# S5 outputs computed with inputs and states as 32-column stationary strips and turned back one block later; input and output weights of a block in two buffers

## The chip, the cores and the metric

The kernel runs on the eight cores of one Trainium2 chip. Every core computes its own window of 192 tokens (W) and nothing is exchanged between cores. The metric is the device time in microseconds of the slowest core, as a median over runs. The profile is one execution, read on the slowest core (core 3).

Engines are named as in the profile: PE is TensorE's matmul, PEld its weight load, DVE is VectorE, ACT is ScalarE, POOL is GpSimd, SP is SyncE (here it only issues DMA transfers and waits).

## The reference, cut to what matters

One layer of a bidirectional backbone. The part around the change is the S5 branch: 64 groups (G) of 16 channels, each a complex linear recurrence with 64 states, run forward and backward over the tokens.

```
def s5_direction(u, h0_re, h0_im, a_re, a_im, log_dt, b_re, b_im, c_re, c_im, reverse):
    a_bar = exp(lam * dt)
    b_bar = ((a_bar - 1) / lam)[..., None] * complex(b_re, b_im)
    bu = einsum('blgp,gnp->blgn', u, b_bar)
    hs = associative_scan(h_i = a_bar * h_(i-1) + bu_i, reverse=reverse)
    y = einsum('blgn,gpn->blgp', hs.real, c_re) - einsum('blgn,gpn->blgp', hs.imag, c_im)

y_s = gelu(y_f + y_r + s5_d * u)
```

After it come a gated unit, two branch projections, the output projection and a channel mixer (the kernel's last phase).

## The kernel before, in words

The program has four phases, each a set of five instruction streams (one per engine) with explicit semaphores, and an end of phase on which all engines meet: input, attention heads, S5 (`phase_s5`) and the tail (`phase_tail`).

`phase_s5` works through 16 blocks (N_BLOCKS, NB) of four groups (GB); with two directions that is eight group-directions (DG) per block. Eight tokens (L5) are taken together, so a window is 24 chunk columns (NCW). After a start-up, all engines run a loop over the block b, each in its own written order:

- PE: `chunk_inputs(b+1)` (L1892, eight products into `x`, from inputs `u` and weights `w1`), `outputs(b-1)`, `kernel_rows(b+1)` (L1879, eight products whose stationary operand has 32 columns, so that four strips of the array work side by side), `turn_weights(b+2)` (L1866, eight transposes). `outputs` first waits until the last outputs were read (`s_yr`), does one or two columns of a modulation product (L300) that shares PSUM bank 7 with the outputs, and then for each group one product with the Toeplitz block `m` (L1910) and two with the output weights `cc` (L1914); these are stationary, 128 columns, and the inputs and states, 24 columns, move.
- ACT: the `decay` of block b, swaps of re and im (L1965, L1966), `own_inputs(b+1)`, `rows(b)` (L1961), `weights(b+1)` (L1954, PSUM to `w1`), `signs(b+2)`, more swaps; the last is that of `pq`.
- DVE: products and sums of the context (L2077 to L2080), the chunk inputs (L2086 to L2088), `states(b-1)` (L2040), `take_outputs(b-2)` (L2046, PSUM to `y_block`), `input_tables(b+2)` (L1713, L2033), then the edge, `join(b)` (L2052), the scan (L2112) and `pq` (L2115).
- POOL: `scaled_weights(b)` (L1819 to L1825), `input_weights` of the imaginary part (L1713), `output_weights(b-1)` (L1842, L1844).
- SP: `load_table(b+4)`, `load_weights(b+4)` (L1733), `load_inputs(b+3)`, modulation weights, `toeplitz(b+1)`, `store_outputs(b-2)` (L1742). `toeplitz` waits for `join`, stores `k_rows` to memory, waits for it to land and issues four loads of `m`. So the store of block b-2's outputs stands in SP's queue behind `join(b+1)`.

`take_outputs(b)` writes one of two buffers, so it waits until the store of block b-2 has landed (`s_yo`). The tail starts when all outputs are stored. The loads of input and output weights have one buffer `bc`, and `load_weights(b)` waits for the last reads of block b-1 on POOL (`s_bs`) and ACT (`s_cs`). A change of column order between time and chunk (`back`, a negative step) is made on the moving operand of `outputs`.

Of the kernel before, what the change touches and what calls it, by code (L numbers as in the profile page):

```python
# [16 lines left out]
ALU = mybir.AluOpType  # L17
# [1623 lines left out]

ADA_FIRST = 6
GATES = 2 * KT
T_RING = 6
# [3 lines left out]
def phase_s5(K):  # L1648
    nc = K.nc
    with ExitStack() as st:  # L1650
        f = lambda name, shape: K.sb(name, shape, stack=st)
        bc = f("bc_block", [P, 4, DG, P_S5])
        bs = f("b_scaled", [P, BS_RING, 2, DG, P_S5])
# [16 lines left out]
        decay = f("scan_decay", [P, DG, POS5])  # L1670
        pq, psw, h = f("pq", [P, 2, DG, NCW]), f("p_swapped", [P, DG, NCW]), f("h_block", [P, DG, NCW])
        fin, h0 = f("s5_first", [P, 2, G_S5]), f("h0", [P, 2, G_S5])
# [4 lines left out]
        turned = bank[:, 5:7, :].rearrange("p b (g c) -> p (b g) c", c=P)  # L1677
        y_ps = bank[:, 7, 0:GB * NCW].rearrange("p (n c) -> p n c", c=NCW)
        rows_ps = bank[:, 4, 0:KS * P_S5]
        mod_ps = bank[:, 7, GB * NCW:GB * NCW + N_ADA]  # L1680
        s_t = [K.sem(f"s5_t_{i}") for i in range(T_RING)]
        s_h0, s_gate = K.sem("s5_h0_in"), K.sem("gate_read")
        gate_ps = lambda j: bank[:, j % GB, 0:W]
        q0 = K.place["ga", 0]
        s_bc, s_m, s_yo = K.sem("s5_bc"), [K.sem(f"s5_m_in_{i}") for i in range(M_RING)], [K.sem(f"s5_y_out_{i}") for i in range(2)]
        s_u = [K.sem(f"s5_u_{i}") for i in range(U_RING)]
# [20 lines left out]
        with nc.Block() as block:  # L1707
# [10 lines left out]
            def _(sync):  # L1718
# [10 lines left out]
                def load_weights(b):  # L1729
                    if b:  # L1730
                        sync.wait_ge(s_bs, b)
                        sync.wait_ge(s_cs, b)
                    sync.dma_start(bc[:, :, :, :], K.i["s5_bc"][b]).then_inc(s_bc, 16)  # L1733

                def load_inputs(b):
                    if b >= U_RING:
                        sync.wait_ge(s_yr, b - U_RING + 1)
                    sync.dma_start(u[:, b % U_RING, :, 1:1 + NU5], K.scratch_u[b].rearrange("t p g c -> (t p) g c")).then_inc(s_u[b % U_RING], 16)
# [5 lines left out]
                def toeplitz(b):  # L1744

                    sync.wait_ge(s_kj, b + 1)
                    sync.dma_start(K.scratch_k[b].rearrange("g p k c -> (g p) k c"), ks[:, :, :]).then_inc(s_kd, 16)
                    sync.wait_ge(s_kd, 16 * (b + 1))
                    if b >= M_RING:
                        sync.wait_ge(s_y, b - M_RING + 1)  # L1750
# [55 lines left out]
            def _(pool):  # L1806
                def scaled_weights(b):

                    pool.wait_ge(s_bc, 16 * (b + 1))
                    ba, bb = (bc[:, i, :, :] for i in range(2))  # L1810
# [12 lines left out]
                    pool.drain()  # L1823
                    pool.tensor_tensor(b1, b1, t1, ALU.add)
                    pool.tensor_tensor(b2, b2, t2, ALU.subtract)  # L1825
                    pool.drain().then_inc(s_bs, 1)

                def output_weights(b):

                    pool.wait_ge(s_cs, b + 1)  # L1830
                    if b >= CC_RING:
                        pool.wait_ge(s_y, b - CC_RING + 1)
                    if b:
# [11 lines left out]

                pool.memset(decay[:, :, :], 0.0)
                pool.drain().then_inc(s_zero, 1)
                for b in range(NB + 1):
# [10 lines left out]
            def _(pe):  # L1859
# [35 lines left out]
                def modulation(first, end):  # L1895
                    for n in range(first, end):
                        ada_products(K, pe, n, ada_raw, mod_ps[:, n:n + 1])

                def outputs(b):

                    if b:
                        pe.wait_ge(s_yr, b)
                    if b + 1 < NB:
                        modulation(ada_block(b), ada_block(b + 1))
                    pe.wait_ge(s_m[b % M_RING], 16 * GB * (b // M_RING + 1))
                    pe.wait_ge(s_h, b + 1)
                    back = slice(None, None, -1)
                    a = 1 + NCW + NCX
# [28 lines left out]
                for b in range(NB):  # L1937
                    if b + 1 < NB:
                        chunk_inputs(b + 1)
                    if b:  # L1940
                        outputs(b - 1)
                    if b + 1 < NB:
                        kernel_rows(b + 1)
                    if b + 2 < NB:
                        turn_weights(b + 2)
                outputs(NB - 1)

            @block.scalar
            def _(act):
# [6 lines left out]
                def rows(b):  # L1956
                    act.wait_ge(s_k, b + 1)
                    if b:
                        act.wait_ge(s_kd, 16 * b)
                        act.wait_ge(s_kj, b)  # L1960
                    act.activation(ks[:, :, :].rearrange("p k c -> p (k c)"), rows_ps, ACT.Copy).then_inc(s_ks, 1)  # L1961

                def swap(dst, src, sign=-1.0):

                    act.activation(dst[0:64], src[64:P], ACT.Copy, scale=-sign)  # L1965
                    return act.activation(dst[64:P], src[0:64], ACT.Copy, scale=sign)  # L1966

                def signs(b):

                    act.wait_ge(s_bc, 16 * (b + 1))  # L1970
                    if b >= 2:
                        act.wait_ge(s_cc, b - 1)
                    act.activation(csign[:, b % 2, 0, :, :], bc[:, 2, :, :], ACT.Copy, scale=K.const["c_sign"])
                    act.activation(csign[:, b % 2, 1, :, :], bc[:, 3, :, :], ACT.Copy).then_inc(s_cs, 1)

# [23 lines left out]
                for b in range(NB):  # L1999
# [19 lines left out]
                    act.wait_ge(s_pq, b + 1)  # L2019
                    swap(psw[:, :, :], pq[:, 1, :, :], 1.0).then_inc(s_psw, 1)  # L2020
                act.wait_ge(s_psw, NB)
                act.wait_ge(s_first, NB)

            @block.vector
            def _(dve):
# [9 lines left out]
                def states(b):  # L2035

                    dve.wait_ge(s_psw, b + 1)
                    if b:
                        dve.wait_ge(s_y, b)
                    dve.tensor_tensor(h[:, :, :], pq[:, 0, :, :], psw[:, :, :], ALU.add).then_inc(s_h, 1)  # L2040

# [21 lines left out]
                input_tables(1)  # L2063
                lows(7, GATES)
                dve.wait_ge(s_h0, 16)
                dve.wait_ge(s_d, 32)
                for g in range(GB):
                    dve.tensor_copy(skip[32 * g:32 * g + 32, :], d_tp[32 * g:32 * g + 32, g:G_S5:GB])
                for b in range(NB):
# [46 lines left out]
                    o.then_inc(s_pq, 1)  # L2116
                dve.drain().then_inc(s_fin, NB)
                take_outputs(NB - 2)
                states(NB - 1)
                take_outputs(NB - 1)  # L2120
# [388 lines left out]
```

## Time and profile before

| | us |
|---|---|
| median of three runs (lowest, highest) | 1448.43 (1447.36, 1451.12) |
| the profiled execution's own time | 1450.75 |
| its span on core 3, the slowest | 1449.0 |
| spans of the other cores | 1427.8 to 1446.1 |
| busy on core 3: PE, PEld, DVE, ACT, POOL | 1112.0, 917.8, 906.4, 581.3, 468.8 |

The own time is measured from outside and the span from the first to the last instruction on the core. Busy times are sums over stages with different limits; the S5 loop is some 290 us of the span.

### The profile page before, as it was taken

To read this page: it belongs to the slowest core of one execution; us is meant where nothing else is said; L and a number is where in the kernel's file an instruction comes from. 1 tells how busy PE (TensorE), PEld (TensorE's weight loads), DVE (VectorE), ACT (ScalarE), POOL (GpSimd) and SP (SyncE) were. 2 spreads that over 40 slices of the span, in tenths; PEclk is the share of its full clock that TensorE was granted. 3 is DMA by queue.
4 is the path that set the end of the run, shared out by engine and by line. 5 is a ranking of instruction groups with operands and counts; after the bars stand their busy time and mean duration, and the time that the engine had idled before them with its cause. 6 is when DMAs were issued, how large, how long until landed. Compare 5 with 4: busy or idle time off the path is not lost. (4 is left out here: it accounts for less than half of the span.)

```text
span 1449.0 us, 30991 instructions; the slowest of 8 cores (1427.8 to 1449.0 us)
## 1 busy us (share of the span) xinstructions
PE 1112.0 (77%) x10810; PEld 917.8 (63%) x10810; DVE 906.4 (63%) x1980; ACT 581.3 (40%) x1258; POOL 468.8 (32%) x546
## 2 busy tenths in 40 slices
PE   3604987878877878878998678579777877689997
PEld 1203675556656755676666578468776777679996
DVE  5883867564756577565223237797988715656764
ACT  3242364435533363326433234222222207465653
POOL 1593125032313313141514154676676510000000
PEclk9756998789989899789999878655555559889999
DMA  8704120002000201002323358344444227847774
GB/s 247 247 1 156 44 81 24 23 15 74 16 17 16 74 15 32 16 30 59 77 57 67 73 157 234 111 114 138 115 120 123 70 53 201 295 150 236 244 247 151
DMA packets 91112, 152.83 MB, mean 105 GB/s; under 512 B 24400, under 2 KB 60640, under 8 KB 90832
## 3 DMA queue, kind: packets, MB, share of 16 engines
q1 hardware_dynamic: 73408, 144.20, 33.1%
q10 hardware_dynamic: 16896, 5.24, 1.7%
q0 software_dynamic: 656, 1.42, 0.8%
q8 instruction: 89, 1.46, 0.4%
q14 instruction: 63, 0.52, 0.1%
HBM read 136.91 MB, written 13.93 MB: 104 GB/s over the span
## 5 line engine op out<-in xcount | busy, mean ns | idle before, releaser
L284 PE MATMUL bank<-hn,w_pair 128*128 128x396 bf16 (+5 forms) x2112 | 368.2, 325 | 13.0 <-DVE k_ch L1471 6.4
L284 PEld LDWEIGHTS bank<-hn,w_pair 128*128 128x128 bf16 x2112 | 207.8, 103 | 122.7 <-issue 38.3
L260 ACT ACTIVATE w_pair<-w_raw 128x1024 bf16<-128x1024 f32 x156 | 162.7, 1047 | 140.3 <-PE tail_bank L284 30.4
L269 DVE TENSOR_TENSOR w_pair<-w_raw,w_pair 128x1024 bf16<-128x1024 f32 (+1 forms) x113 | 145.6, 1289 | 111.8 <-ACT w_pair L260 108.8
L269 POOL TENSOR_TENSOR w_pair<-w_raw,w_pair 128x1024 bf16<-128x1024 f32 x43 | 91.6, 2130 | 324.2 <-ACT w_pair L260 323.5
L1892 PE MATMUL s_banks<-u_block,w 128*128 128x137 f32 x256 | 60.0, 423 | 62.3 <-ACT w L1954 59.7
L1892 PEld LDWEIGHTS s_banks<-u_block,w 128*128 128x128 f32 x256 | 56.5, 320 | 67.6 <-issue 67.6
L284 PE MATMUL tail_bank<-hn,w_pair 128*128 128x192 bf16 x1056 | 92.0, 250 | 7.0 <-DVE hn L2339 4.1
L284 PEld LDWEIGHTS tail_bank<-hn,w_pair 128*128 128x128 bf16 x1056 | 88.6, 99 | 10.5 <-issue 10.0
L1471 DVE SCALAR_TENSOR_TENSOR k_ch<-bank,conv_w_t,k_ch 128x128 f32<-128x128 f32 (+1 forms) x256 | 76.4, 353 | 18.2 <-ACT k_ch L1302 12.1
L1471 DVE SCALAR_TENSOR_TENSOR v_ch<-bank,conv_w_t,v_ch 128x128 f32<-128x128 f32 (+1 forms) x256 | 76.9, 353 | 13.1 <-ACT v_ch L1302 5.9
L1406 ACT ACTIVATE u<-bank 128x128 f32<-128x128 f32 x88 | 22.0, 278 | 151.6 <-PE bank L1239 150.8
L300 PEld LDWEIGHTS s_banks<-cond_silu,ada_raw 128*128 128x128 f32 x384 | 62.1, 255 | 9.2 <-issue 9.2
L300 PE MATMUL s_banks<-cond_silu,ada_raw 128*128 128x1 f32 x384 | 61.3, 291 | 8.4 <-DMA ada_raw<-in_w_ada 4.8
L1914 PE MATMUL s_banks<-h_block,cc 128*128 128x24 f32 x256 | 57.6, 352 | 0.0
L1914 PEld LDWEIGHTS s_banks<-h_block,cc 128*128 128x128 f32 x256 | 53.6, 290 | 0.0
L284 PE MATMUL s_banks<-hn,w_pair 128*128 128x192 bf16 x384 | 38.2, 266 | 16.5 <-PEq L219 12.0
L1591 DVE SCALAR_TENSOR_TENSOR state_chain<-state_chain,carry,bank 128x128 f32<-128x128 f32 x72 | 22.0, 344 | 43.8 <-PE bank L1257 43.6
L1223 PE MATMUL bank<-state_chain,k_ch 128*128 128x128 f32 x112 | 21.0, 315 | 36.0 <-DVEq L1568 36.0
L1842 POOL TENSOR_TENSOR cc<-c_signed,s_records 128x576 f32<-128x576 f32 x32 | 39.4, 1252 | 26.1 <-PE s_banks L1914 26.1
L284 PEld LDWEIGHTS s_banks<-hn,w_pair 128*128 128x128 bf16 x384 | 36.1, 106 | 18.1 <-issue 17.2
L284 PE MATMUL tail_bank<-acts,w_pair 128*128 128x192 bf16 x528 | 44.9, 246 | 2.5 <-DVE w_pair L269 2.3
(388 smaller groups left out, 2343.2 us busy)
## 6 DMA issues: line engine op xcount, KB each, us to landing
w_raw<-in_w_gu SPq DMA_DIRECT2D x44, 512.0 KB, 5.0
w_raw<-in_w_qkvz SPq DMA_DIRECT2D x32, 512.0 KB, 3.9
ada_raw<-in_w_ada SPq DMA_DIRECT2D x24, 512.0 KB, 3.9
ada_raw<-in_w_ada_rows SPq DMA_DIRECT2D x16, 512.0 KB, 5.9
w_raw<-in_w_down SPq DMA_DIRECT2D x16, 512.0 KB, 4.8
u_block<-scratch_u SPq DMA_DIRECT2D x16, 320.0 KB, 3.9
x_t<-in_x SPq DMA_DIRECT2D x8, 560.0 KB, 18.0
scratch_u<-k_ch ACTq DMA_DIRECT2D x16, 272.0 KB, 3.5
```

The source lines that it names most:

```text
L260: act.activation(K.w_pair[:, q % PAIRS, 0, 0:kt, :], K.w_raw[:, q % RAW, 0:kt, :], ACT.Copy).then_inc(K.w_high, 1)
L269: eng.tensor_tensor(K.w_pair[:, q % PAIRS, 1, 0:kt, :], K.w_raw[:, q % RAW, 0:kt, :], K.w_pair[:, q % PAIRS, 0, 0:kt, :], ALU.subtract).th ...
L284: mm = pe.matmul(out, K.w_pair[:, q % PAIRS, w, k, :], x(a, k), start=begin and i == 0, stop=end and i == n - 1)
L300: mm = pe.matmul(out, raw[:, n % raw.shape[1], k, :], K.cond[:, k, 0:1], start=k == 0, stop=k == KT - 1)
L1223: pe.matmul(bank[:, c, 0:C], unit(k_ch[:, par, a], un, k_rev[:, a]), state_of(c, j), start=True, stop=True).then_inc(s.ks, 1)
L1406: act.activation(u[:, c, :], bank[:, c, C:2 * C], ACT.Copy).then_inc(s.u, 1)
L1471: o = dve.scalar_tensor_tensor(out=dst, in0=src, scalar=col, in1=dst, op0=ALU.mult, op1=ALU.add)
L1591: o = dve.scalar_tensor_tensor(out=sv, in0=sv, scalar=K.carry[:, un, PAIR * g + a:PAIR * g + a + 1], in1=bank[:, c, 2 * C:3 * C], op0=ALU. ...
L1842: pool.tensor_tensor(dst[:, rows, :, :], csign[:, b % 2, i, rows, :].unsqueeze(2).to_broadcast(sh), powers.unsqueeze(3).to_broadcast(sh), ...
L1892: mm = pe.matmul(x[:, d, g, :], w1[:, b % 2, n, :], u[:, b % U_RING, g, X_FROM[d]:X_FROM[d] + X5], start=True, stop=True)
L1914: mm = pe.matmul(y_ps[:, g, :], flat(late(b, n)), h[:, n, order], start=False, stop=d == 1, skip_group_check=True)
```

## The change

In `outputs` the operands change places: the inputs (`u`) and the states (`h_padded`) are now stationary, in 32 columns (24 used), and the Toeplitz block and the output weights move, 128 columns. A group's result then stands as 32 rows in PSUM, four groups in four strips (`y_rows_ps`). ACT copies these rows to SBUF (`output_rows`), PE transposes them one block later (`turn_outputs`), and DVE takes them from there as before. The states of the backward direction are written in reversed order already, by two smaller instructions in `states`, and `rows` writes the kernel rows reversed. The first products free `u`, `m`, `cc` and `h` (`s_yt`), the transpose releases `take_outputs` (`s_y`). PE's order, DVE's order and the waits around them change, and `bc` gets two buffers.

```
-        bc = f("bc_block", [P, 4, DG, P_S5])
+        bc = f("bc_block", [P, 2, 4, DG, P_S5])
...
+        y_rows_ps = bank[:, 7, 0:P]
+        y_ps = bank[:, 7, P:2 * P].rearrange("p (n c) -> p n c", c=32)[:, :, 0:NCW]
...
                 def load_weights(b):
-                    if b:
-                        sync.wait_ge(s_bs, b)
-                        sync.wait_ge(s_cs, b)
+                    if b >= 2:
+                        sync.wait_ge(s_bs, b - 1)
+                        sync.wait_ge(s_cs, b - 1)
...
                 def outputs(b):
                     if b:
                         pe.wait_ge(s_yr, b)
-                    if b + 1 < NB:
-                        modulation(ada_block(b), ada_block(b + 1))
                     pe.wait_ge(s_m[b % M_RING], 16 * GB * (b // M_RING + 1))
                     pe.wait_ge(s_h, b + 1)
...
                     for g in range(GB):
-                        pe.matmul(y_ps[:, g, :], m[:, b % M_RING, g, :], u[:, b % U_RING, g, a:a + NCW][:, back], start=True, stop=False, skip_group_check=True)
-                        for d in range(2):
+                        taps = m[:, b % M_RING, g, :].rearrange("p (t c) -> p t c", c=P_S5)[:, ::-1, :]
+                        pe.matmul(y_rows_ps[32 * g:32 * g + 32, :], u[:, b % U_RING, g, X_WIN[0]:X_WIN[0] + 32], taps, start=True, stop=False, skip_group_check=True)
+                    for d in range(2):
+                        for g in range(GB):
                             n = d * GB + g
-                            order = back if d else slice(None)
-                            mm = pe.matmul(y_ps[:, g, :], flat(late(b, n)), h[:, n, order], start=False, stop=d == 1, skip_group_check=True)
-                    mm.then_inc(s_y, 1)
+                            mm = pe.matmul(y_rows_ps[32 * g:32 * g + 32, :], h_padded[:, n * NCW:n * NCW + 32], flat(late(b, n)), start=False, stop=d == 1, skip_group_check=True)
+                    mm.then_inc(s_yt, 1)
+
+                def turn_outputs(b):
+                    pe.wait_ge(s_ytc, b + 1)
+                    pe.transpose(bank[:, 7, P:2 * P], y_rows[:, :], K.ident[:, :]).then_inc(s_y, 1)
...
                 for b in range(NB):
                     if b + 1 < NB:
                         chunk_inputs(b + 1)
-                    if b:
-                        outputs(b - 1)
+                    if b >= 2:
+                        turn_outputs(b - 2)
                     if b + 1 < NB:
                         kernel_rows(b + 1)
                     if b + 2 < NB:
                         turn_weights(b + 2)
+                    if b:
+                        outputs(b - 1)
+                        if b + 1 < NB:
+                            pe.wait_ge(s_ytc, b)
+                    if b + 1 < NB:
+                        modulation(ada_block(b), ada_block(b + 1))
...
+                def output_rows(b):
+                    act.wait_ge(s_yt, b + 1)
+                    if b:
+                        act.wait_ge(s_y, b)
+                    act.activation(y_rows[:, :], y_rows_ps, ACT.Copy).then_inc(s_ytc, 1)
...
                     swap(psw[:, :, :], pq[:, 1, :, :], 1.0).then_inc(s_psw, 1)
+                    if b:
+                        output_rows(b - 1)
...
                     if b:
                         states(b - 1)
+                    if b + 2 < NB:
+                        input_tables(b + 2)
                     if b >= 2:
                         take_outputs(b - 2)
-                    if b + 2 < NB:
-                        input_tables(b + 2)
```

The order on PE in one turn of the loop, from the chunk inputs (`u_block,w`) to the next ones, before (`m_block` and `h_block,cc` are `outputs`, four pairs of them; `cc,b_scaled` the kernel rows, `ident,wt_re` the turned weights, L300 the modulation):

```order
L1892 MATMUL s_banks<-u_block,w 128x137 x8
L300 MATMUL s_banks<-cond_silu,ada_raw 128x1 x8
L1910 MATMUL s_banks<-u_block,m_block 128x24
L1914 MATMUL s_banks<-h_block,cc 128x24 x2
...
L1879 MATMUL s_banks<-cc,b_scaled 32x128 x8
L1866 MATMUL s_banks<-ident,wt_re 128x128 x8
```

And after:

```order
L1898 MATMUL s_banks<-u_block,w 128x137 x8
L1923 MATMUL s_banks<-ident,y_rows 128x128
L1885 MATMUL s_banks<-cc,b_scaled 32x128 x8
L1872 MATMUL s_banks<-ident,wt_re 128x128 x8
L1913 MATMUL s_banks<-m_block,u_block 32x128 x4
L1917 MATMUL s_banks<-cc,h_block 32x128 x8
L300 MATMUL s_banks<-cond_silu,ada_raw 128x1 x8
```

The outputs and the modulation moved from the place right behind the chunk inputs to the end of the turn, and one transpose of the outputs of the block before the last stands in their place.

The order on DVE in the middle of one turn, from the chunk inputs to the slot sums, before:

```order
L2088 TENSOR_TENSOR g_tmp<-s_banks,s_records 128x96
L2040 TENSOR_TENSOR h_block<-pq,p_swapped 128x192
L2046 COPY y_block<-s_banks 128x96
L1713 TENSOR_TENSOR wt_re<-b_scaled,s_records 128x512 x2
L2033 TENSOR_TENSOR wt_re<-wt_re,wt_im 128x1024
L2098 TENSOR_TENSOR slot_states<-slot_sums,slot_swapped 128x8x7
```

And after:

```order
L2117 TENSOR_TENSOR g_tmp<-s_banks,s_records 128x96
L2067 TENSOR_TENSOR h_block<-pq,p_swapped 128x96 x2
L1718 TENSOR_TENSOR wt_re<-b_scaled,s_records 128x512 x2
L2059 TENSOR_TENSOR wt_re<-wt_re,wt_im 128x1024
L2074 COPY y_block<-s_banks 128x96
L2127 TENSOR_TENSOR slot_states<-slot_sums,slot_swapped 128x8x7
```

The copy of the outputs, with its waits, now stands behind the input tables, and the states are two instructions. At the loop's end DVE writes the last states before it takes the outputs of block 14; before, it took those first.

## Rows read from the trace of the kernel before

**Rows 1.** Busy time by stage: the S5 loop's stretch (stretch, us, engines, clock, DMA).

```profile
898.00:1155.00 257.00, 190.67 (x1165) 178.86 (x1163) 214.29 (x400) 74.39 (x223) 166.65 (x174) 0.59 0.42 115
```

**Rows 2.** Timeline, DVE: starts of blocks 2, 14 and 15 (start, us).

```profile
933.87 2.21 DVE L2077 TENSOR_TENSOR ctx_products<-s_banks,s_records 128x448 f32<-128x448 f32 x4
...
1142.65 2.21 DVE L2077 TENSOR_TENSOR ctx_products<-s_banks,s_records 128x448 f32<-128x448 f32 x4
...
1154.94 2.22 DVE L2077 TENSOR_TENSOR ctx_products<-s_banks,s_records 128x448 f32<-128x448 f32 x4 [0.83 <-PE s_banks L1892]
```

**Rows 3.** Waits between 933 and 1143 us (sum, times, longest).

```profile
POOL b_scaled L1819 <- DMA bc_block<-in_s_bc: 26.5, 8, 6.9
...
DVE y_block L2046 <- DMA scratch_y<-y_block: 18.0, 5, 4.9
```

**Rows 4.** Timeline of one period, 982 to 1002 us, all engines.

```profile
982.80 2.21 DVE L2077 TENSOR_TENSOR ctx_products<-s_banks,s_records 128x448 f32<-128x448 f32 x4
...
985.75 1.08 PE L1879 MATMUL s_banks<-cc,b_scaled 128*32 128x128 f32 x16
...
989.57 1.02 ACT L1954 ACTIVATE w<-s_banks 128x1024 f32<-128x1024 f32 x1
...
990.84 3.99 PE L1892 MATMUL s_banks<-u_block,w 128*128 128x137 f32 x16 [2.10 <-ACT w L1954]
...
991.78 0.26 DVE L2046 COPY y_block<-s_banks 128x96 f32<-128x96 f32 x1 [3.24 <-DMA scratch_y<-y_block]
...
995.81 0.21 DVE L2098 TENSOR_TENSOR slot_states<-slot_sums,slot_swapped 128x56 f32<-128x56 f32 x1
...
999.02 2.19 POOL L1713 TENSOR_TENSOR wt_im<-b_scaled,s_records 128x512 f32<-128x512 f32 x2 [0.24 <-issue]
...
999.33 2.10 DVE L2115 TENSOR_TENSOR pq<-g_scan,s_records 128x192 f32<-128x192 f32 x2
```

**Rows 5.** Timeline, block 14: DVE beside a POOL instruction, then without one.

```profile
1147.67 2.61 POOL L1844 TENSOR_TENSOR cc<-cc,cc_im 128x1152 f32<-128x1152 f32 x1
1148.11 2.39 DVE L2040 TENSOR_TENSOR h_block<-pq,p_swapped 128x192 f32<-128x192 f32 x1
...
1150.59 0.20 DVE L2098 TENSOR_TENSOR slot_states<-slot_sums,slot_swapped 128x56 f32<-128x56 f32 x1
...
1153.49 0.63 DVE L2115 TENSOR_TENSOR pq<-g_scan,s_records 128x192 f32<-128x192 f32 x2
```

**Rows 6.** By line, 933 to 1143 us: durations ns (min/median/max); chunk inputs as a group.

```profile
L2078 DVE COPY slot_states<-h x12: 158/492/1161, 936.0 to 1125.8; 128x8 f32<-128x8 f32 x12
L1866 PEld LDWEIGHTS s_banks<-ident,wt_re x96: 182/230/230, 933.3 to 1131.5; 128*128 128x128 f32 x96
L1866 PE MATMUL s_banks<-ident,wt_re x96: 421/421/477, 933.3 to 1131.7; 128*128 128x128 f32 x96
L1892 PE MATMUL s_banks<-u_block,w 128*128 128x137 f32 x192 | 44.9, 423 | 48.5 <-ACT w L1954 48.5
```

**Rows 7.** DMA times to landing, 933 to 1143 us: loads of `bc` (L1733), stores of `y_block` (L1742).

```profile
DMA to landing us min/median/max: 2.5/3.1/4.5
DMA to landing us min/median/max: 1.9/2.2/2.3
```

**Rows 8.** Timeline, the loop's end, 1155 to 1187 us.

```profile
1167.25 0.26 DVE L2046 COPY y_block<-s_banks 128x96 f32<-128x96 f32 x1 [3.59 <-DMA scratch_y<-y_block]
...
1167.76 6.96 PE L300 MATMUL s_banks<-cond_silu,ada_raw 128*128 128x1 f32 x32 [3.56 <-DVE y_block L2046]
...
1168.61 0.22 DVE L2052 SCALAR_TENSOR_TENSOR k_rows<-strip_eye,s_skip,k_rows 128x16 f32<-128x16 f32 x1
...
1173.96 12.88 SPq L1742 DMA_DIRECT2D scratch_y<-y_block  x4
...
1180.05 0.26 DVE L2046 COPY y_block<-s_banks 128x96 f32<-128x96 f32 x1 [9.10 <-PE s_banks L1914]
...
1186.62 0.18 DVE L333 TENSOR_TENSOR mod<-s_banks,vecs 128x24 f32<-128x24 f32 x1 [0.17 <-DVE y_block L2046]
```

More of the change, by code:

```diff
@@ L1642 @@
 ADA_FIRST = 6
+PAD = 32 - NCW
 GATES = 2 * KT
@@ L1670, in phase_s5 @@
         decay = f("scan_decay", [P, DG, POS5])
-        pq, psw, h = f("pq", [P, 2, DG, NCW]), f("p_swapped", [P, DG, NCW]), f("h_block", [P, DG, NCW])
+        pq, psw = f("pq", [P, 2, DG, NCW]), f("p_swapped", [P, DG, NCW])
+        h_padded, y_rows = f("h_block", [P, DG * NCW + PAD]), f("y_rows", [P, P])
+        h = h_padded[:, 0:DG * NCW].rearrange("p (n c) -> p n c", c=NCW)
         fin, h0 = f("s5_first", [P, 2, G_S5]), f("h0", [P, 2, G_S5])
@@ L1684, in phase_s5 @@
         q0 = K.place["ga", 0]
-        s_bc, s_m, s_yo = K.sem("s5_bc"), [K.sem(f"s5_m_in_{i}") for i in range(M_RING)], [K.sem(f"s5_y_out_{i}") for i in range(2)]
+        s_bc, s_m, s_yo = [K.sem(f"s5_bc_{i}") for i in range(2)], [K.sem(f"s5_m_in_{i}") for i in range(M_RING)], [K.sem(f"s5_y_out_{i}") for i in range(2)]
         s_u = [K.sem(f"s5_u_{i}") for i in range(U_RING)]
@@ L1749, in toeplitz @@
                     if b >= M_RING:
-                        sync.wait_ge(s_y, b - M_RING + 1)
+                        sync.wait_ge(s_yt, b - M_RING + 1)
                     rows = K.scratch_k[b]
@@ L1807, in scaled_weights @@
                 def scaled_weights(b):
-                    pool.wait_ge(s_bc, 16 * (b + 1))
-                    ba, bb = (bc[:, i, :, :] for i in range(2))
+                    pool.wait_ge(s_bc[b % 2], 16 * (b // 2 + 1))
+                    ba, bb = (bc[:, b % 2, i, :, :] for i in range(2))
                     table_ready(pool, b)
@@ L1831, in output_weights @@
                     if b >= CC_RING:
-                        pool.wait_ge(s_y, b - CC_RING + 1)
+                        pool.wait_ge(s_yt, b - CC_RING + 1)
                     if b:
@@ L1846, in _ @@
                 pool.memset(decay[:, :, :], 0.0)
+                pool.memset(h_padded[:, :], 0.0)
                 pool.drain().then_inc(s_zero, 1)
@@ L1945, in _ @@
                         turn_weights(b + 2)
+                    if b:
[4 more added lines that the diff above has]
+                        modulation(ada_block(b), ada_block(b + 1))
+                turn_outputs(NB - 2)
                 outputs(NB - 1)
+                turn_outputs(NB - 1)
             @block.scalar
@@ L1960, in rows @@
                         act.wait_ge(s_kj, b)
-                    act.activation(ks[:, :, :].rearrange("p k c -> p (k c)"), rows_ps, ACT.Copy).then_inc(s_ks, 1)
+                    act.activation(ks[:, :, :], rows_ps.rearrange("p (k c) -> p k c", c=P_S5)[:, ::-1, :], ACT.Copy).then_inc(s_ks, 1)
                 def swap(dst, src, sign=-1.0):
@@ L1966, in swap @@
                     return act.activation(dst[64:P], src[0:64], ACT.Copy, scale=sign)
+                def output_rows(b):
[3 more added lines that the diff above has]
+                    act.activation(y_rows[:, :], y_rows_ps, ACT.Copy).then_inc(s_ytc, 1)
                 def signs(b):
-                    act.wait_ge(s_bc, 16 * (b + 1))
+                    act.wait_ge(s_bc[b % 2], 16 * (b // 2 + 1))
                     if b >= 2:
                         act.wait_ge(s_cc, b - 1)
-                    act.activation(csign[:, b % 2, 0, :, :], bc[:, 2, :, :], ACT.Copy, scale=K.const["c_sign"])
-                    act.activation(csign[:, b % 2, 1, :, :], bc[:, 3, :, :], ACT.Copy).then_inc(s_cs, 1)
+                    act.activation(csign[:, b % 2, 0, :, :], bc[:, b % 2, 2, :, :], ACT.Copy, scale=K.const["c_sign"])
+                    act.activation(csign[:, b % 2, 1, :, :], bc[:, b % 2, 3, :, :], ACT.Copy).then_inc(s_cs, 1)
                 def own_inputs(b):
@@ L2020, in _ @@
                     swap(psw[:, :, :], pq[:, 1, :, :], 1.0).then_inc(s_psw, 1)
+                    if b:
+                        output_rows(b - 1)
+                output_rows(NB - 1)
                 act.wait_ge(s_psw, NB)
@@ L2038, in states @@
                     if b:
-                        dve.wait_ge(s_y, b)
-                    dve.tensor_tensor(h[:, :, :], pq[:, 0, :, :], psw[:, :, :], ALU.add).then_inc(s_h, 1)
+                        dve.wait_ge(s_yt, b)
+                    for rows, order in ((slice(0, GB), slice(None)), (slice(GB, DG), slice(None, None, -1))):
+                        last = dve.tensor_tensor(h[:, rows, :], pq[:, 0, rows, :][:, :, order], psw[:, rows, :][:, :, order], ALU.add)
+                    last.then_inc(s_h, 1)
                 def take_outputs(b):
@@ L2064, in _ @@
                 lows(7, GATES)
+                dve.wait_ge(s_zero, 1)
                 dve.wait_ge(s_h0, 16)
@@ L2117, in _ @@
                 dve.drain().then_inc(s_fin, NB)
+                states(NB - 1)
                 take_outputs(NB - 2)
-                states(NB - 1)
                 take_outputs(NB - 1)
```

10 lines of the change are left out of this document (4 added, 6 removed).

## The prediction

> **What bounds the kernel now.** I read four views in this order. First the busy time by stage: in the S5 loop's stretch DVE is busy 214 of 257 us, PE 191, POOL 167, at a mean granted clock of 0.59, nearly always the lower level of 1.2 GHz [rows 1]. DVE is the fullest, but not full.
>
> Then the timeline of DVE for the length of one block. I call "period" the time from one block's first context product to the next one's. Blocks 2 to 14 start at 933.87 and 1142.65, twelve periods of 17.4 us [rows 2]. Block 14 needs no input tables and takes 12.3 us [rows 2].
>
> Third, the waits: DVE stands 18.0 us, in five pieces of up to 4.9, before `take_outputs`, until the store of the block two before has landed [rows 3]. That store waits in SP's queue behind `toeplitz`. PE waits 48.5 us for ACT's copy of the weights [rows 6]. So neither is PE the bound, nor is DVE kept busy; they hand work to each other.
>
> Fourth, the timelines of single periods, for what lengthens DVE's own instructions. From the slot states to the end of `pq` it takes 995.81 to 1001.43, 5.6 us, while POOL works [rows 4], and 1150.59 to 1154.12, 3.5 us, while POOL is idle [rows 5]. `states` takes 2.39 us beside POOL's addition of 2.61 [rows 5]. The tiny copy of h0 takes 158 ns at best, 492 in the median and 1161 at worst [rows 6]. Work of DVE that meets POOL is blocked for a good part of POOL's instruction.
>
> **The outputs on PE.** Twelve products with 128-column weights took at most 5.3 us: the last modulation ends at 1174.72, and DVE copies the result at 1180.05 [rows 8]. The new form is that of the kernel rows, 16 passes in 1.08 us [rows 4]; 24 passes take about 1.6, with the start 1.8. The transpose is new: 0.42 us by its matmul record alone, 0.65 with its weight load [rows 6]. I take 0.65 with the handover. PE loses some 3 us of work per block. PE waits now, so this by itself is worth nothing inside the loop; it counts only where PE is last.
>
> **The new chain in a period.** `take_outputs(b-2)` now waits for the transpose, which PE does behind `chunk_inputs(b+1)`, so I follow that chain from the period's start. The chunk inputs begin 8.04 us after it, behind ACT's copy of the weights (982.80 to 990.84); the h0 copy was 0.2 over its best there, which makes 7.8 [rows 4]. They take 3.99 us wholly at 1.2 GHz [rows 4] and 3.74 in the mean (44.9 by 12) [rows 6]. With 3.74, the transpose's 0.65, the copy's 0.26 [rows 4] and the free stretch from the slot states to `pq`, 3.53 [rows 5], the period is 16.0 us. The input tables lie beside the chunk inputs, and the wait for the store is gone: its data land some 2.2 us after issue [rows 7], while DVE is still at the tables. What is late next is the transpose.
>
> To 16.0 come POOL's blockings. The h0 copy costs 0.33 in the median (492 less 158) and up to 1.0 [rows 6]. The last stretch costs nothing or up to 2.1 (5.6 less 3.5). POOL's scaled weights and `wt_im` (2.19 [rows 4]) start when `bc` has landed and stand partly before that stretch, so I take 0.5, nearer to none. Together 16.8 us, with ends of 16.0 and 19.1. Twelve periods: 12 x (16.8 - 17.4) = -7.2 us.
>
> **What rests on nothing else.** The first two periods wait for block 3's weights, whose load is not moved: 0. Period 14 had no tables to wait for, and now has the chunk chain: 16.0 instead of 12.3, +3.7. The modulation now starts behind ACT's `output_rows`, about 1.1 us into the next period (two half swaps and a copy on ACT, an estimate of a little over a third each, from the 1.02 that its 1024-column copy takes [rows 4]); two columns cost 6.96 [rows 8], so they end at 8.1, 0.3 later than the chunk inputs could begin. Two such blocks, +0.5. If the modulation is one column it is hidden by DVE's sums.
>
> **The second buffer of `bc`.** POOL waits 26.5 us for these loads [rows 3], but their issue comes after the Toeplitz loads in SP's queue, and they land 3.1 us after it [rows 7]. The buffer takes away SP's wait for POOL and ACT, not the place in the queue. It lets POOL start earlier by at most the 6.9 us of the longest wait [rows 3]; as POOL is not waited for, I cost it at nothing, covered by DVE's 16 us. If that cover went, POOL's run would slide into DVE's last stretch (rival 3).
>
> **The states in two instructions.** The one instruction's time is that of 192 columns; two of 96 cost one more start, some 0.1 us, and two chances to be blocked. They lie before the tables and so beside the chunk inputs: 0, up to 2.4 [rows 5] when POOL adds.
>
> **The loop's end.** Before, from block 15's start to the modulation's store: 1154.94 [rows 2] to 1186.62 [rows 8], 31.7 us. Twice DVE waits for old outputs on PE, the first time behind two columns of modulation (9.1 us [rows 8]). After: no chunk inputs follow; the two columns start at 1.1 and end at 8.0, the transpose ends at 8.7, the copy at 8.9. `join` ends 1.6 us after the start of that copy (1167.25 to 1168.83 [rows 8]), so at 10.3. From there SP needs 5.1 to issue the store of block 12 (1173.96 [rows 8]), which lands in 2.2 [rows 7], at 17.6. Then the copy of block 14 (0.26), the outputs of block 15 (1.8), ACT's copy (about 0.4), the transpose (0.65), the last copy and 0.4 to the store: 21.2 to 22. I take 22.2, a gain of 9.5, with bounds of 8 and 10.5.
>
> **The sum.** -7.2 + 3.7 + 0.5 - 9.5 = -12.5 us. On the profiled execution's own 1450.75 this is 1438.3. That execution lies 2.3 us above the median of the runs, so I predict 1436. What comes before the loop and the tail behind it are taken unchanged; the tail starts only when S5's outputs are stored, so it shifts by the whole.
>
> **Rival 1, a clean loop.** If POOL's run falls wholly beside DVE's wait for the transpose, the period is 16.0 to 16.3: 12 x (-1.4 to -1.1) + 4.2 - 10 = -19 to -23, or 1425 to 1430. For it: POOL's output weights start when the outputs are done, near the period's end, so that its run falls into the first part of DVE's period. Against it: the h0 copy is blocked more often than not [rows 6].
>
> **Rival 2, the loop gives back what the end gains.** The wait for the store is replaced by an equally long one for the transpose, and the period stays at 17.4 to 17.9: 0 to +6, with +4.2 - 9.5 a sum of -5 to +1, or 1443 to 1449. For it: DVE's waits before `take_outputs` were only 18.0 us in 210 [rows 3], 1.5 per period, and the new chain has no slack at all.
>
> **Rival 3, slower by blocking.** The copy of the outputs now splits DVE's period into a first part without slack and a last part of nine small instructions. If `bc` lands late (4.5 instead of 3.1 [rows 7]), POOL's scaled weights and `wt_im` meet exactly this part, as in the period shown: +2.1, and the h0 copy +1.0. The period is then 18.5 to 19.1, and 12 x (1.1 to 1.7) + 4.2 - 9.5 = +8 to +15: 1456 to 1464. It decides from a period of 17.9 on. The Trainium skill, "SBUF — State Buffer", Terms, says that the port pair that VectorE and GpSimd share is held exclusively for a whole instruction and the loser fully blocks. By that rule each of the nine could wait for one POOL instruction. The trace agrees for `states` (2.39 beside 2.61 [rows 5]) and measured 2.1 for the nine together.
>
> **Rival 4, a colder clock.** PE does 3 us less per period and idles more before the chunk inputs. If the granted clock, 0.59 in the loop [rows 1], stays at 1.2 GHz through every chunk input, each takes 3.99 instead of 3.74: 13 x 0.25 = +3 us, 1439, and at most +5 with the modulation's end. The Trainium skill, "TensorE: Matmul & The Clock Gate", Part 1, says that the throttled state is the default and that activity releases it; that speaks against this change, as activity is what it takes away. No row shows the loop with less work on PE.
>
> **How the numbers follow.** The forecast (period 16.4 to 17.2) has 0.40, rival 4 0.12, rival 1 0.15, rival 2 0.16, rival 3 0.17. A measurement of this kernel can tell about 0.3%, 4.3 us, from no change: faster is below 1444.1, slower above 1452.8. The first three are all faster, rival 2 by a quarter: 0.71. The same: rival 2's other part and a mild rival 3, 0.14. Slower: 0.15. The range runs from rival 1's lower end, 1425, to 1450, which leaves out most of rival 3. For the forecast alone it is 1431 to 1441.
>
> **What would show it.** The changed profile should show twelve periods of 16.4 to 17.2 us, DVE's wait before `take_outputs` on the transpose instead of the store, the outputs on PE in under 2 us, a granted clock of 0.5 to 0.6, period 14 near 16 us and 22 us from block 15's start to the modulation's store. I am wrong if the waits before `take_outputs` sum to more than before while DVE's small instructions also lengthen, if ACT's `output_rows`, which stands between the swap of `pq` and the next block's swaps, holds up ACT, or if the tail does not shift by what S5 gains.

## The result, and the profile after

The changed kernel takes 1456.01 us in the median (1451.42 to 1490.72, nine runs), the kernel before 1448.43 on the same chip (1445.15 to 1452.4, nine runs): a ratio of 1.0052, 95% interval 1.0028 to 1.0076. It is slower, by about 0.5%, where 1436 was forecast. (A ratio here compares undisturbed runs alone, so it need not be the quotient of two medians.) The profiled execution took 1456.01, with a span of 1454.5 on core 5, the slowest, from which the rows of after come; those of before come from its slowest, core 3.

The loop's stretch in the busy time by stage (columns as in [rows 1]):

```profile
897.00:1160.00 263.00, 152.55 (x1170) 139.33 (x1172) 197.85 (x389) 71.70 (x222) 174.53 (x170) 0.67 0.42 115
```

PE lost 38 us of work, DVE 16, and the mean granted clock is 0.67 instead of 0.59. Nothing got fuller but POOL, and yet the loop is longer. The waits between 934 and 1160 us (sum, times, longest) show what took the place of the store's wait in [rows 3]:

```profile
DVE y_block L2074 <- PE s_banks L1923: 42.8, 11, 4.3
...
PE s_banks L1898 <- ACT w L1970: 31.3, 11, 4.4
POOL b_scaled L1824 <- DMA bc_block<-in_s_bc: 26.3, 10, 4.6
POOL cc L1847 <- PE s_banks L1917: 23.2, 10, 3.3
```

DVE waits for the transpose in nearly every period, 3.9 us each, and POOL waits for the outputs of PE before it makes output weights. One period of the timeline, to be read against [rows 4]:

```profile
1070.75 2.21 DVE L2106 TENSOR_TENSOR ctx_products<-s_banks,s_records 128x448 f32<-128x448 f32 x4
...
1073.11 2.02 DVE L2109 TENSOR_REDUCE slot_sums<-ctx_products 128x112 f32<-128x1792 f32 x1
1073.12 2.63 POOL L1849 TENSOR_TENSOR cc<-cc,cc_im 128x1152 f32<-128x1152 f32 x1
...
1078.57 3.99 PE L1898 MATMUL s_banks<-u_block,w 128*128 128x137 f32 x16 [2.88 <-ACT w L1970]
...
1082.36 0.36 PE L1923 MATMUL s_banks<-ident,y_rows 128*128 128x128 f32 x1
...
1082.89 0.26 DVE L2074 COPY y_block<-s_banks 128x96 f32<-128x96 f32 x1 [4.13 <-PE s_banks L1923]
1083.07 0.43 DVE L2127 TENSOR_TENSOR slot_states<-slot_sums,slot_swapped 128x56 f32<-128x56 f32 x1
...
1084.25 0.43 PE L1913 MATMUL s_banks<-m_block,u_block 128*32 128x128 f32 x8
...
1084.49 0.62 PE L1917 MATMUL s_banks<-cc,h_block 128*32 128x128 f32 x16
...
1085.35 2.55 POOL L1847 TENSOR_TENSOR cc<-c_signed,s_records 128x576 f32<-128x576 f32 x2 [1.92 <-PE s_banks L1917]
1085.51 1.43 DVE L2141 TENSOR_TENSOR_SCAN g_scan<-scan_decay,g_in 128x200 f32<-128x200 f32 x1
...
1087.06 2.29 DVE L2144 TENSOR_TENSOR pq<-g_scan,s_records 128x192 f32<-128x192 f32 x2
1087.87 2.52 POOL L1847 TENSOR_TENSOR cc_im<-c_signed,s_records 128x576 f32<-128x576 f32 x2
...
1089.28 1.14 DVE L2106 TENSOR_TENSOR ctx_products<-s_banks,s_records 128x448 f32<-128x448 f32 x2
```

The copy of the outputs comes 12.1 us after the period's start, about where the chain put it. What is long is what follows: from the slot states (1083.07) to the end of `pq` (1089.35) it is 6.3 us, against 3.53 where POOL is idle [rows 5]. The outputs are done 14.4 us into the period; that sets POOL free for its output weights, and these run beside `scan` and `pq`.

The loop's end, to be read against [rows 8]:

```profile
1178.91 2.21 DVE L2106 TENSOR_TENSOR ctx_products<-s_banks,s_records 128x448 f32<-128x448 f32 x4
...
1180.38 5.93 PE L300 MATMUL s_banks<-cond_silu,ada_raw 128*128 128x1 f32 x32 [3.61 <-ACT y_rows L1989]
...
1193.21 7.59 SPq L1747 DMA_DIRECT2D scratch_y<-y_block  x4
...
1200.58 0.18 DVE L333 TENSOR_TENSOR mod<-s_banks,vecs 128x24 f32<-128x24 f32 x1 [0.17 <-DVE y_block L2074]
```

From block 15's start to the modulation's store it is 21.7 us instead of 31.7.

One core and one period can mislead, so the same points were read off the timelines of all eight cores, for blocks 2 to 13 (96 periods a kernel). "Last stretch" is the slot states' start to the end of `pq`. The forecast's column is built from its terms (7.8 + 0.33; + 3.74; + 0.65 and 0.26; 3.53 + 0.5).

| mean per period, us | forecast | before | after |
|---|---|---|---|
| chunk inputs start | 8.1 | 9.02 | 8.33 |
| chunk inputs end | 11.9 | 12.71 | 12.30 |
| slot states start | 12.8 | 12.74 | 12.86 |
| last stretch | 4.03 | 4.90 | 5.94 |
| period | 16.8 | 17.59 | 18.73 |

Over the eight cores the loop grew by 6.0 us in the mean: twelve periods 12 x 1.14 = +13.7, period 14 +2.9 (12.7 to 15.6), the end -10.2 (30.4 to 20.2), the first two periods -0.4.

### The profile page after: what moved, and what is told of

Read it like the earlier page. It is cut to its first block and busy times, and to the rows that moved or that the text cites. A ratio compares the mean times of both kernels' runs of the same rounds, so it can differ in the third digit from the quotient of the medians.

```text
span 1454.5 us, 31116 instructions; the slowest of 8 cores (1430.3 to 1454.5 us)
## 1 busy us (share of the span) xinstructions
PE 1065.5 (73%) x10826; PEld 866.3 (60%) x10826; DVE 898.5 (62%) x1996; ACT 583.4 (40%) x1274; POOL 485.3 (33%) x547
## 5 line engine op out<-in xcount | busy, mean ns | idle before, releaser
L284 PE MATMUL bank<-hn,w_pair 128*128 128x396 bf16 (+5 forms) x2112 | 372.5, 328 | 13.2 <-DVE k_ch L1471 6.3
L300 PE MATMUL s_banks<-cond_silu,ada_raw 128*128 128x1 f32 x384 | 74.2, 325 | 73.0 <-ACT y_rows L1989 68.1
L300 PEld LDWEIGHTS s_banks<-cond_silu,ada_raw 128*128 128x128 f32 x384 | 73.3, 295 | 77.0 <-issue 77.0
L1847 POOL TENSOR_TENSOR cc<-c_signed,s_records 128x576 f32<-128x576 f32 x32 | 42.9, 1361 | 32.7 <-PE s_banks L1917 32.7
L284 PE MATMUL s_banks<-hn,w_pair 128*128 128x192 bf16 x384 | 37.7, 265 | 18.1 <-PEq L219 12.1
L284 PEld LDWEIGHTS tail_bank<-acts,w_pair 128*128 128x128 bf16 x528 | 43.2, 98 | 5.2 <-issue 5.1
L1849 POOL TENSOR_TENSOR cc<-cc,cc_im 128x1152 f32<-128x1152 f32 x16 | 43.9, 2746 | 2.3
```

Source lines behind the costliest of these rows:

```text
L284: mm = pe.matmul(out, K.w_pair[:, q % PAIRS, w, k, :], x(a, k), start=begin and i == 0, stop=end and i == n - 1)
L300: mm = pe.matmul(out, raw[:, n % raw.shape[1], k, :], K.cond[:, k, 0:1], start=k == 0, stop=k == KT - 1)
L1847: pool.tensor_tensor(dst[:, rows, :, :], csign[:, b % 2, i, rows, :].unsqueeze(2).to_broadcast(sh), powers.unsqueeze(3).to_broadcast(sh), ...
L1849: pool.tensor_tensor(now, now, ctmp[:, :, :, :], ALU.subtract).then_inc(s_cc, 1)
```

## The experiments

Theory A: POOL's output weights, released early by the fast outputs, block DVE's last stretch. Theory B: the chain over ACT, PE and the transpose sets the period, and blockings lie beside its wait. The table gives what all runs showed (time in us; ratio to the kernel before with its interval; the other columns as above).

| run | median | ratio | period | slot states start | last stretch |
|---|---|---|---|---|---|
| e1_hold_pq | 1445.44 | 0.9960 (0.9924 to 0.9996) | 17.49 | 12.53 | 5.04 |
| e2_hold_scan | 1445.89 | 0.9964 (0.9939 to 0.9989) | 17.70 | 12.38 | 5.40 |
| e3_bc_single | 1463.15 | 1.0092 (1.0058 to 1.0126) | 19.20 | 12.72 | 6.56 |
| e4_old_defer | 1474.44 | 1.0118 (1.0072 to 1.0163) | 18.35 | 13.28 | 5.15 |
| e5_take_last | 1434.25 | 0.9877 (0.9841 to 0.9913) | 17.11 | 11.68 | 5.35 |
| e6_last_cc4 | 1436.93 | 0.9824 (0.9783 to 0.9864) | 15.84 | 10.49 | 5.26 |
| e7_last_bc_early | 1434.35 | 0.9903 (0.9867 to 0.9939) | 17.07 | 11.66 | 5.33 |
| e8_last_cc4_bc_early | 1417.04 | 0.9778 (0.9741 to 0.9815) | 15.84 | 10.54 | 5.21 |
| e9_outputs_thrice | 1453.76 | 1.0016 (0.9996 to 1.0037) | 18.03 | 12.68 | 5.43 |
| e10_small_weights | 1437.60 | 0.9920 (0.9893 to 0.9948) | 17.02 | 12.28 | 4.82 |
| e11_old_small_weights | 1429.82 | 0.9853 (0.9796 to 0.9910) | 15.70 | 11.96 | 3.79 |

**e1 and e2: hold POOL's output weights back.** In the changed kernel, POOL waits for the block before (e2 with `s_scan` in place of `s_pq`):

```diff
                     if b:
                         pool.wait_ge(s_cc, b)
+                    if b >= 2:
+                        pool.wait_ge(s_pq, b - 1)
```

> The changed kernel, with one wait more: POOL's output weights of block b start only when DVE has finished pq of block b-2. Theory A (blocking): the fast new outputs release POOL's output weights 14.2 us into a period of 18.8, where they block DVE's scan (0.99 instead of 0.57 us) and pq (2.37 instead of 0.71). With the wait both run free, the period falls by about 2 us to 16.5 to 17 and twelve periods give 20 to 25 us back: about 1432, ratio to the kernel before 0.985 to 0.992. Theory B (the chain itself): the loss is DVE's wait for the transpose behind the chunk inputs; POOL's work only moves and blocks the next block's h0 copy and tables instead, so the period stays within 0.5 us and the time within 6 us of the changed kernel's 1456, ratio 1.001 to 1.006.

> The changed kernel, with POOL's output weights of block b held until DVE has finished the scan of block b-2, not pq. Theory A: the scan runs free (0.57 us), pq is still blocked (2 us or more), so between a quarter and a third of the gain of holding until pq: period about 18.2, time 1447 to 1452. Theory B: no change against the changed kernel, 1456 within 4.

Both take back the loss: 1.24 and 1.03 us per period. So e2, of which a quarter to a third of e1's gain was expected, gives nearly as much, though `pq` stays at 1.68 there. In e1 `pq` falls from 2.36 to 0.72 per period and `scan` from 0.96 to 0.63. But the period stays above the 16.5 to 17 that theory A wanted. The weights now meet the states and the products of h: `states` rises from 0.66 to 2.47, `h_products` from 0.50 to 1.34. The first lies beside DVE's wait, which shrinks from 3.60 to 1.75; the second doesn't.

**e3: the second buffer of `bc` undone** in the changed kernel:

```diff
-                    if b >= 2:
-                        sync.wait_ge(s_bs, b - 1)
-                        sync.wait_ge(s_cs, b - 1)
+                    if b:
+                        sync.wait_ge(s_bs, b)
+                        sync.wait_ge(s_cs, b)
```

> The changed kernel with the waits of one bc buffer put back: a block's weights are loaded only when POOL and ACT have read those of the block before. Theory A and B: the load's place in SP's queue is the same, so 1456 within 4 and a period within 0.3 us. If the second buffer is what keeps POOL's scaled weights out of DVE's last stretch, the period grows by 0.5 to 1 us and the time by 6 to 12.

POOL's scaled weights start 11.9 us into the period instead of 7.35 (means of the eight cores, here and below), so they too run into the last stretch: 6.56 instead of 5.94. The buffer is worth 0.5 us per period, some 0.4% of the time (1.0092 against 1.0052).

**e4 and e5: the copy of the outputs moved.** In e4, the kernel before, it goes behind the input tables; in e5, the changed kernel, behind `pq`, where nothing of the block stands behind it:

```diff
-                    if b >= 2:
-                        take_outputs(b - 2)
...
                     o.then_inc(s_pq, 1)
+                    if b >= 2:
+                        take_outputs(b - 2)
```

> The kernel before with one edit: DVE copies the outputs behind the input tables instead of ahead of them; outputs, PE's order and bc as before. The wait for the store (1.7 us per period on the mean of the cores) is then covered by the tables, and there is no transpose to wait for. If that wait was worth its size: period 16 to 16.8 instead of 17.6, time 1432 to 1442. If what it covered was POOL's work, which now blocks the tables more: period 17.3 to 18, time 1446 to 1455. With the tables earlier and PE waiting longer for the copy, the loop's end stays at 30 us.

> The changed kernel with DVE's copy of the outputs moved behind pq, to the end of the period. DVE no longer waits for the transpose (3.2 us per period before), and the next outputs on PE, which wait for that copy, release POOL's output weights only after pq. Theory A: both losses go, period 14.5 to 16.5, time 1405 to 1430, with scan 0.57 and pq 0.7 us. Theory B: only the wait goes, period 15.5 to 16, and scan and pq stay blocked as they are: 1412 to 1425. Both are faster; the durations of scan and pq tell them apart.

In e4 POOL's output weights start 3.8 us into the period instead of 4.7, and the input tables are blocked for longer: `wt_re`'s two products take 3.3 instead of 2.86 per period, their sum 2.78 instead of 1.45. DVE's wait for the store, 1.69 per period, is gone, but the tables now also wait 0.79 for PE's turned weights. The period of 18.35 is above both expectations, and the kernel is slower by 1.2% (1.0118).

In e5 the waits of DVE between 930 and 1130 us, on core 5, hold nothing for the transpose any more:

```profile
DVE g_in L2135 <- ACT edge_swapped L1982: 2.5, 11, 0.2
```

3.60 us of waiting went, but the period fell by only 1.62, to 17.11, above what either theory expected. `pq` runs free (0.71), but the scan does not (1.21). The same instructions of POOL now meet the tables (lines, 930 to 1130 us: busy us, mean ns; first after, then e5):

```profile
L1718 DVE TENSOR_TENSOR wt_re<-b_scaled,s_records 128x512 f32<-128x512 f32 x20 | 17.7, 925 | 0.0
```

```profile
L1718 DVE TENSOR_TENSOR wt_re<-b_scaled,s_records 128x512 f32<-128x512 f32 x23 | 45.7, 2021 | 0.0
```

So the wait and the blockings trade places: a wait of DVE is also where blockings cost nothing.

**e9: the outputs on PE three times over** (the changed kernel, all twelve products repeated into the same place):

```diff
+                    for _ in range(3):
                         for g in range(GB):
...
```

> The changed kernel with the twelve output products done three times over, the later ones overwriting the earlier with the same values: 2 us more work on PE in each period, and nothing else. Theory A (the early release of POOL's output weights is what costs): POOL starts at 16 instead of 14.2 us into the period, the scan and part of pq run free, and the kernel with more work is faster: period 17.5 to 18.2, time 1443 to 1450, about as with POOL held until the scan. Theory B (PE's chain costs): later outputs make the rows' copy and the modulation later, the period stays or grows by up to 1 us: 1456 to 1470.

More work on PE made the loop faster than the changed kernel's: the period fell by 0.70, as POOL is released later and `pq` takes 1.60 instead of 2.36. Only the loop's end is 3 us longer (23.2). So the time, 1453.76, misses theory A's 1443 to 1450, and the intervals of the two ratios (1.0016 and 1.0052) overlap; the period is what shows the gain. It was the outputs' early end that hurt the last stretch.

**e10 and e11: POOL's output weights cut** to one of nine positions from block 3 on, all waits kept, in the changed kernel and in the one before:

```diff
                     now = cc[:, b % CC_RING, :, :, :]
+                    part = L5 + 1 if b < CC_RING else 1
...
-                            sh = [P, GB, L5 + 1, P_S5]
+                            sh = [P, GB, part, P_S5]
+                            powers = powers[:, :, 0:part]
```

> The changed kernel, but from block 3 on GpSimd's output weights cover one of nine positions of each table instead of all nine (the rest keeps the values of an earlier block, so outputs and kernel rows are of the wrong weights); all waits stay. GpSimd's run of about 7.6 us per block shrinks to under 1.5. Theory A (these instructions block DVE's scan and pq, and that is what the period lengthened by): scan and pq fall from 3.3 together to 1.2 to 1.6, the period from 18.7 to 16.0 to 17.0, the time by 20 to 33 us, to 1423 to 1436. Theory B (the chain over PE and ACT sets the period, the blockings lie beside a wait): scan and pq fall too, but the wait for the transpose grows by as much, the period stays within 18.2 to 18.8, the time at 1450 to 1457.

> The kernel before with the same cut of GpSimd's output weights from block 3 on (outputs and kernel rows of the wrong weights). Theory A says that the weights ran beside the states and the input tables there, and cost about 0.4 on the states and up to 1 on the tables: period 16.2 to 17.3 instead of 17.6, 4 to 16 us, less than in the changed kernel, whose cut is then worth 10 to 20 us more. Theory B: the cut is worth the same in both kernels, within 5 us.

In the changed kernel `pq`'s halves lose their blocking (durations ns, min/median/max, core 5, 930 to 1130 us; first after, then e10):

```profile
L2144 DVE TENSOR_TENSOR pq<-g_scan,s_records x22: 357/1058/1319, 937.5 to 1125.6; 128x192 f32<-128x192 f32 x22
```

```profile
L2146 DVE TENSOR_TENSOR pq<-g_scan,s_records x24: 344/357/609, 941.2 to 1128.3; 128x192 f32<-128x192 f32 x24
```

The period falls by 1.71 and theory B's 18.2 to 18.8 is refuted, though the time, 1437.6, misses theory A's 1436 by little. But the cut is worth as much in the kernel before: 1.89 per period and 21 us, against 1.71 and 18 us. There it frees the tables (2.86 to 1.37), `pq` (1.39 to 0.88) and the states (0.89 to 0.40). So theory A is right on what lengthens the last stretch and wrong as the whole cause of the loss: both kernels pay POOL's output weights, in different places. With them cut, the new order's period is still 1.32 longer than the old one's (17.02 against 15.70): 0.32 up to the slot states, 1.03 in the last stretch. What is left for that stretch in e10 is mainly POOL's `wt_im`: it runs beside the stretch for 1.5 us per period, and in e11, where POOL's run comes later, for less than 0.1. That this accounts for the 1.03 is read from the timelines; no run moved it alone in a kernel with the cut.

**e6, e7 and e8: the better version.** e6 is e5 with e1's hold and `CC_RING` 4 instead of 3; e7 is e5 with the load of `bc` one turn earlier in SP's queue; e8 is both.

```diff
-U_RING, BS_RING, CC_RING, M_RING = 5, 3, 3, 3
+U_RING, BS_RING, CC_RING, M_RING = 5, 3, 4, 3
...
-                        load_weights(b + 4)
+                    if b == 0:
+                        load_weights(4)
...
+                    if b + 5 < NB:
+                        load_weights(b + 5)
                     if b + 1 < NB:
                         toeplitz(b + 1)
```

> The kernel with the copy at the period's end (1434), with four instead of three buffers of output weights, and these held until pq of block b-2 is done: POOL starts right at the period's start instead of 2.1 us into it, and so works while DVE reads PSUM, which does not block. Theory A: tables 3.95 falls to 2.5 to 3 us, period 15.5 to 16.3 instead of 17.1, time 1412 to 1425. Theory B or a POOL that is the bound with its waits: period within 0.4 us, 1430 to 1438.

> The kernel with the copy at the period's end (1434), with each load of bc issued one turn earlier in SP's queue, ahead of the Toeplitz store instead of behind it. POOL then need not wait for bc and its scaled weights follow at once on the output weights, 9.4 us into the period or a little later, as now: they start at 9.9. So 1434 within 5. If their lateness is what blocks the edge and the scan (1.0 and 1.2 instead of 0.3 and 0.57 us), the period falls by 0.5 to 1 us, time 1420 to 1428.

> The version with the copy of the outputs last, a fourth buffer of output weights and their start held until pq, and in addition bc's load one place earlier in SP's queue. Theory A: GpSimd's scaled weights start some 2 to 3 us earlier in DVE's period and leave the scan free; period 15.4 to 15.9 instead of 15.84, 1428 to 1436 by the medians. Rival: the load only moves GpSimd's run onto the tables and the reduce of the states, the period stays at 15.8 to 16.2 and the time within 4 us of 1436.

The earlier load gains nothing in the period, in e7 or in e8: POOL's scaled weights start at 9.6 and 8.3 us instead of 9.7 (e5) and 8.6 (e6). The fourth buffer with the hold puts POOL's products at the start of the period, beside the context products and the sums. One period of e6 on its slowest core, core 0:

```profile
983.90 2.21 DVE L2108 TENSOR_TENSOR ctx_products<-s_banks,s_records 128x448 f32<-128x448 f32 x4
...
983.96 2.30 POOL L1849 TENSOR_TENSOR cc<-c_signed,s_records 128x576 f32<-128x576 f32 x2 [1.32 <-DVE pq L2144]
...
986.21 2.30 POOL L1849 TENSOR_TENSOR cc_im<-c_signed,s_records 128x576 f32<-128x576 f32 x2
986.36 2.02 DVE L2111 TENSOR_REDUCE slot_sums<-ctx_products 128x112 f32<-128x1792 f32 x1
...
988.65 2.62 POOL L1851 TENSOR_TENSOR cc<-cc,cc_im 128x1152 f32<-128x1152 f32 x1
...
989.09 2.47 DVE L2069 TENSOR_TENSOR h_block<-pq,p_swapped 128x96 f32<-128x96 f32 x2
```

Four of POOL's five instructions for the output weights cost DVE almost nothing there; only the last blocks `states`. With a period of 15.84, e6 and e8 take about 2% less than the kernel before (0.9824 and 0.9778), and some more than that less than the changed one. The hold and the fourth buffer were not tried one at a time on top of e5.

## Why the prediction was wrong

**The step that failed** is "the last stretch costs nothing or up to 2.1 ... I take 0.5, nearer to none". It measured 2.4: 5.94 us against the free 3.53. The rest of the period came as forecast: with the slot states at 12.86 instead of 12.8, the last stretch holds 1.9 of the 1.9 us by which the period missed. The value chosen also spoiled the comparison. The forecast period was set against a measured 17.4 in which the same stretch took 4.90 in the mean, of which the change removed nothing. The whole gain of 0.6 per period was this stretch's free value put in place of its real one; with 4.90 kept, the same chain gives 12.8 + 4.9 = 17.7, no gain at all.

**What blocked it** was misplaced too. Rival 3 named the scaled weights and `wt_im` behind a late `bc`. Its price (period 18.5 to 19.1, 1456 to 1464) is what came, but by luck: the scaled weights start at 7.35, earlier than before, and most of the blocking comes from the output weights, whose release the change itself moved. `pq` and the scan, which run beside them, hold 2.0 of the 2.4 (they fall from 2.36 to 0.72 and from 0.96 to 0.63 in e1). `pq` alone, 2.36 after and 1.39 before, holds 0.97 of the 1.04 by which the stretch is longer than in the kernel before. The 1.1 that e10 takes off the stretch is less, as `wt_im` slides into it there. Rival 1 saw them start near the period's end and took that for a point in favour, as their run was to fall into the next period's start. They came earlier: the outputs ended 14.4 us after the start in the period shown, and four of DVE's instructions still stood behind that.

The Trainium skill, "SBUF — State Buffer", Who interferes with whom, says that an instruction of VectorE with two inputs in SBUF contends with GpSimd's reads, and one with at most one such input, outside VectorE's two-port modes (which a copy can enter and a reduction cannot), does not. The trace agrees: a half of `pq` ranges from 357 to 1319 ns, while the sums take 2.02 us beside POOL's addition of 2.63 in the period shown, and 2.02 in e10 as well. The h0 copy, with its one input in SBUF, is blocked all the same (157 to 1782 ns in the periods between 934 and 1160 us); no run here shows in which mode it ran. The prediction used the lock for every instruction of the last stretch (ten per period, where it counted nine), the short reduction among them, and never asked which of DVE's others are free of it; e6 is built on that difference.

**The chain** came to its forecast sum with terms that each were off by a quarter of a microsecond at most: the chunk inputs start at 8.33 (8.13 forecast) and take 3.97 (3.74), and from their end to the copy's end it is 0.65 (0.91). What is late next is the transpose, as forecast, and rival 2's exchange of waits took place too (3.60 per period for the transpose, 1.69 before for the store), but by itself it moved the slot states' start by 0.1. The outputs took 0.86 us in the period shown (1084.25 to 1085.11) and not 1.6, as they ran at the higher clock (below); those of the last block, at a granted clock of 0.50, took 1.51.

**The clock, rival 4**: a colder loop did not come, as the mean granted clock rose to 0.67, although PE does less. But its condition on the chunk inputs came true and its price was paid: they run at 1.2 GHz and take 3.97 us instead of 3.69 in the mean before, or of the 3.74 forecast. It was 0.2 to 0.3 us per period.

**The second buffer of `bc`**, costed at nothing, is worth 0.5 us per period (e3). The reason given, that POOL is not waited for, was not enough: POOL blocks without being waited for, and when it runs decides what it blocks.

**The smaller terms** held: period 14 +2.9 (+3.7 forecast), the loop's end -10.2 (-9.5), with 21.7 us on the slowest core for the 22.2 of the forecast. The states in two instructions cost nothing: 0.66 per period, 0.89 before.

## What to carry to other kernels

Cost a stretch that a change does not touch at the same measured mean on both sides of the comparison; a free value from an undisturbed block belongs on neither side unless the change removes the disturbance. When two engines block each other, a faster producer moves the moment at which the other engine is released: list what will run beside it then, and which of those instructions have two inputs in SBUF. A wait that is removed from the blocked engine takes away the place in which blockings were free.

## What the runs showed of the hardware

Less work on PE went with a higher granted clock here: 0.67 for 153 us busy in 263, 0.59 for 191 in 257 [rows 1]. But the amount of work does not explain it: in e9, with the outputs three times over, PE is busy for 0.66 of blocks 2 to 13 instead of the changed kernel's 0.58, and the clock is 0.69 instead of 0.68 (means of the eight cores). What distinguishes the two levels in general, no run here shows. Within one period both levels stand (busy time by stage; the stretches of the chunk inputs, of kernel rows with turn and outputs, and of PE's idleness behind them):

```profile
1078.50:1082.50 4.00, 3.93 (x17) 3.82 (x17) 0.27 (x1) 0.31 (x2) 3.62 (x8) 0.50 0.30 116
1082.60:1085.20 2.60, 2.51 (x49) 1.83 (x48) 1.68 (x8) 0.41 (x2) 0.83 (x1) 1.00 0.00 0
1085.20:1089.20 4.00, 0.00 (x0) 0.00 (x0) 3.74 (x4) 0.00 (x0) 3.85 (x4) 1.00 0.19 57
```

The chunk inputs run at 1.2 GHz, and the clock is at 2.4 GHz for the short passes right behind them, although PE had no pause of note between the two; it is still there in the idle time that follows. So the kernel rows' 16 passes took 0.65 us where [rows 4] showed 1.08, and the modulation and the chunk inputs, the two long runs of the period, stayed slow (0.51 from 1072.2 to 1075.7 us for the modulation). The new outputs' 24 passes of 32 columns take 0.86 us from the first to the last.
